# An opening whose first products need the high parts only, and a last output piece stored as 256, 128 and 128 columns

## The chip, the cores and the metric

The kernel runs on one core of a Trainium2 chip. The metric is the device time of one execution in microseconds, lower being better: 796.17 us is the median of three runs of the kernel before (795.9 to 796.85). Engines are named as in the profile: PE is TensorE, PEld its weight loads, DVE is VectorE, ACT is ScalarE, POOL is GpSimd, SP is SyncE, whose queue issues most of the DMAs.

## The reference

A chain of two blocks over x of 256 tokens by 1024 features, all in float32. The first block has a layer with a gated linear recurrence and one with stick-breaking attention, each followed by a gated feed-forward layer; the second has block-sparse attention beside a chunked recurrence, merged by gates. What the change touches is the beginning and the end:

```python
def rmsnorm(x, gain):
    return x * lax.rsqrt(jnp.mean(x * x, axis=-1, keepdims=True) + RMS_EPS) * gain
...
hn = rms_norm(h, mix_norm[0])
u = hn @ lru_w_in + lru_b_in            # the first products: columns 1024.. ("rec") come first
...
ple = (p @ w_ple) * jax.nn.sigmoid(h @ w_ple_gate)
return h + ple                          # 256 x 1024, the output
```

p is 256 tokens by 256, w_ple 256 by 1024. p @ w_ple depends on inputs only, so the kernel computes it at the very start, while x and the first weights still arrive.

## The kernel before, in words

Every large float32 product a @ b is made of three products of fp32r halves: hi x hi, lo x hi and hi x lo, where hi is the operand written as fp32r and lo the remainder. ACT writes the hi of a weight chunk (`split_part`, L1187), DVE subtracts to get lo (L1806 to L1812), PE waits for both counts (`part_ready`, L501 to L503), and SP loads the chunks in order into a ring of four buffers. The order on each engine is written out by hand, engine by engine, with semaphores between them.

**Opening.** SP issues p, w_ple in two halves of 512 columns, the two 128-token blocks of x, and the first chunk of w_in in four parts (L437 to L443). PE turns p (L693) and the gains (L714), and ACT and DVE split p into phi and plo (L1281, L1957). ACT writes the hi of four quarters of w_ple (L1284) in one run and DVE their lo (L1960) in one run; a quarter is 128 rows by 512 columns. `ple_products(n, tiles)` (L697) then makes, per quarter k and per token block, hi x hi, hi x lo and lo x hi in that order, each with 512 moving columns: 12 products for the left half n = 0, six for token block 0 of the right half. Next come 16 turns of the scaled x (`first_transposes`, L674; the token factor is made by ACT L1286, L1289 and DVE L1963 to L1970), and last the six products of token block 1 of the right half (L723). The gain copy (L1972) stands on DVE behind the scaling of token block 0, and PE waits for it before the turns. Then the first chunk of w_in begins (L750): per 128 rows of features six products of 256 columns, for which ACT (`norm_hi`, L1227) and DVE (`norm_lo`, L1832) write hi and lo of the normed x pair by pair. PSUM banks of the opening are named in L123 and L124.

**End.** The last product is h @ w_ple_gate (L1073 to L1090): four chunks in the order of `OUT_ORDER` (L99), two for each half of the output columns. In the last two chunks token block 1 is made as two halves of 256 columns, each in a bank of its own: twelve products per half and chunk. For these products 128 columns of xhi or xlo are the stationary operand and the weight chunk moves:

```python
for half in range(2):
    last = gate_half(c, half)
```

ACT takes the sigmoid of a half (L1786), DVE multiplies it by p @ w_ple and adds it to h (L2685, L2686), and SP stores it (L492). The kernel ends when SP has seen the last store land (L493).

Of the kernel before, what the change touches and what calls it, by code (L numbers as in the profile page):

```python
# [29 lines left out]
P = 128  # L30
S = 256
# [66 lines left out]

OUT_ORDER = ((0, 0), (1, 0), (0, 1), (1, 1))  # L99
# [23 lines left out]
FIRST_BANKS = ((5, 7), (1, 1), (2, 2), (3, 3))  # L123
PLE_BANKS = ((4, 6), (0, 4))  # L124
# [8 lines left out]
def parts_done(c, n):  # L133

    return n if c == 0 else 2 * c + 2 + n
# [34 lines left out]
def build(nc, t, out):  # L170
    ctx = ExitStack()
    with ctx:
# [121 lines left out]
        def cst(name, n=128):  # L294
# [32 lines left out]
        ple_hi_done, ple_lo_done, ple_mm, ple_read, ple_act = map(  # L327
            sem, ("ple_hi_done", "ple_lo_done", "ple_mm", "ple_read", "ple_act"))
# [52 lines left out]
        def _(sp):  # L381
# [111 lines left out]
            sp.wait_ge(y_out, 80)  # L493
# [3 lines left out]
        def _(pe):  # L497
# [21 lines left out]
            def columns_part(c, b, hi, lo, k0, k1, ready, count, k_tiles=DT, cols=S):  # L519

                if k0 == 0 and c:
                    for q in range(cols // S):
                        pe.wait_ge(banks_read, b + q + 1)
                for k in range(k0, k1):
                    if k % (k_tiles // parts(c)) == 0:
                        part_ready(c, k // (k_tiles // parts(c)) + 1)
                    if k % 2 == 0:
                        pe.wait_ge(ready, count + k // 2 + 1)
                    for q in range(cols // S):
                        for m in range(2):  # L530
                            last = product(bank[(b + q) % 4][:, m * S:(m + 1) * S], c % RING,
                                           k * cols + q * S + m * P, hi[:, k, :], lo[:, k, :],
                                           k == 0 and m == 0, k == k_tiles - 1, True)
                if k1 == k_tiles:
                    last.then_inc(chunk_done, 1)
# [138 lines left out]
            def first_transposes(a):  # L674

                for j in range(4):
# [20 lines left out]
            def ple_products(n, *tiles):  # L697

                for k in range(2):
                    pe.wait_ge(ple_lo_done, 2 * n + k + 1)  # L700
                    wh, wl = ple_hi[:, 2 * n + k, :], ple_lo[:, 2 * n + k, :]
                    for a in tiles:
                        dst, rows = bank[PLE_BANKS[n][a]][:, :], slice(a * P, (a + 1) * P)
                        nc.tensor.matmul(dst, phi[:, k, rows], wh, start=k == 0, stop=False)
                        nc.tensor.matmul(dst, phi[:, k, rows], wl, start=False, stop=False)
                        last = nc.tensor.matmul(dst, plo[:, k, rows], wh, start=False, stop=k == 1)
                last.then_inc(ple_mm, 1)

# [40 lines left out]
            pe.wait_ge(ple_act, 1)  # L749
# [311 lines left out]
            def gate_half(c, half):  # L1061

                dst = bank[6 + half][:, 0:S]
                for k in range(4):
                    kk = 4 * OUT_ORDER[c][1] + k
                    xh, xl = xhi[:, kk, P:], xlo[:, kk, P:]
                    wh, wl = (w[:, (c0 + c) % RING, k * WIDE + half * S:k * WIDE + (half + 1) * S] for w in (whi, wlo))
                    nc.tensor.matmul(dst, xh, wh, start=kk == 0, stop=False)
                    nc.tensor.matmul(dst, xh, wl, start=False, stop=False)
                    last = nc.tensor.matmul(dst, xl, wh, start=False, stop=kk == DT - 1)  # L1070
                return last

            for c in range(4):  # L1073
                n, r = OUT_ORDER[c]
                chunk_ready(None, c0 + c)
                for a in range(2):
                    if n and a:
                        for half in range(2):
                            last = gate_half(c, half)
                            if r and half == 0:  # L1080
# [13 lines left out]
        def _(pool):  # L1094
            pool.wait_ge(s_relb, 16)
# [82 lines left out]
        def _(act):  # L1178
# [103 lines left out]
            for n in range(4):  # L1282
# [22 lines left out]
            ple_copy(1, 0, 2)  # L1305
# [6 lines left out]
            ple_copy(0, 1, 1)  # L1312
# [12 lines left out]
            def last_tap(j):  # L1325

                act.wait_ge(chunk_done, STAGES["rec"][0] + j + 5)
                for m in range(2):
                    f = 2 * j + m
                    tap = COL["conv_w"] + 3 * DT + f  # L1330
                    ins = nc.scalar.activation(rc[:, j, m * S:(m + 1) * S], bank[j][:, m * S:(m + 1) * S],
                                               ACT.Identity, bias=conv_bias[:, f:f + 1],
                                               scale=par[:, tap:tap + 1])
                ins.then_inc(tap_ready, 1)
# [434 lines left out]
            for n in range(2):  # L1769
                for c in (2 * n, 2 * n + 1):  # L1770
                    ahead(c0 + c)
                for a in range(2):
# [6 lines left out]
                    if n and a:  # L1779
                        for half in range(2):  # L1780
                            cols = slice(half * S, (half + 1) * S)
                            if half:
                                act.wait_ge(chunk_done, c0 + 3 + 5)
                            else:
                                act.wait_ge(pg_mm, 3)
                            nc.scalar.activation(xg[:, 1, cols], bank[6 + half][:, 0:S], ACT.Sigmoid)\  # L1786
# [7 lines left out]
        def _(dve):  # L1794
# [163 lines left out]
            for n in range(4):  # L1958
# [7 lines left out]
            nc.vector.tensor_scalar(stat[:, 4:5], stat[:, 0:1], 1.0 / D, EPS, ALU.mult, ALU.add).then_inc(ms_ready, 1)  # L1966
            dve.wait_ge(sd_first, 1)
# [58 lines left out]
            def convolve(j):  # L2026
# [6 lines left out]
                for tap in (2, 1, 0):  # L2033
                    marks = []
                    for m in range(2):
# [5 lines left out]
                            out=dst, in0=bank[j][:, m * S:(m + 1) * S - late], scalar=col("conv_w", tap * DT + f),  # L2041
# [635 lines left out]
            for n in range(2):  # L2677
                cols = slice(n * WIDE, (n + 1) * WIDE)
                for a in range(2):
                    if n and a:  # L2680
                        for half in range(2):
                            part = slice(half * S, (half + 1) * S)
                            cols = slice(WIDE + half * S, WIDE + (half + 1) * S)
                            dve.wait_ge(pg_sig, 4 + half)
# [69 lines left out]
```

## Time and profile before

| | before |
|---|---|
| time, median of 3 runs | 796.17 us |
| time of the profiled execution | 797.49 us |
| its span in the trace | 794.9 us |
| PE busy / weight loads busy | 788.3 us (99%) / 684.4 us (86%) |
| DVE / ACT / POOL busy | 596.0 (75%) / 533.7 (67%) / 206.2 us (26%) |
| clock granted to PE over the span | 0.999 of 2.4 GHz |
| bytes moved | 147.40 MB, 185 GB/s on average |

The profiled execution took 2.6 us more than its span, and was 1.32 us above the median of the three runs. Times in the trace count from the span's start. A row of the timeline gives its start in us, its length in us, the engine, the line, the operation, output and inputs, their shapes and how many were merged, and in brackets the idle time before it with what ended it. Neighbouring products on PE overlap in the records, since a product's record ends after the next one began: what one product costs is the step from start to start.

### The profile page before, as it was taken

How to read it: one execution, taken by the hardware profiler on the slowest of the kernel's cores; microseconds unless marked ns; L12 is line 12 of the kernel's file. 1: busy time of each engine (PE TensorE's matmuls, PEld its weight loads, DVE VectorE, ACT ScalarE, POOL GpSimd, SP SyncE). 2: the span in 40 equal slices, each digit the busy share in tenths (PEclk: the TensorE clock that was granted, in tenths of full speed). 3: DMA queues.
4: the chain of work that ended last, by engine and by line, in shares of the span. 5: the costliest groups of instructions: out<-in, count | busy, mean ns of one | idle time of the engine just before them, and what ended most of it. 6: DMA issues, size and time to landing. Idle time of an engine off the chain costs nothing.

```text
span 794.9 us, 11905 instructions
## 1 busy us (share of the span) xinstructions
PE 788.3 (99%) x4409; PEld 684.4 (86%) x4409; DVE 596.0 (75%) x775; ACT 533.7 (67%) x897; POOL 206.2 (26%) x308
## 2 busy tenths in 40 slices
PE   8999999999999999999999999999999999999998
PEld 7999888888888899997888888888999899888887
DVE  6999878666655568996677666546777999998755
ACT  6898398766674576656787766747565966678333
POOL 0140036433321204665235433302100550000000
PEclk9999999999999999999999999999999999999999
DMA  8955679766656636444776666565466355552611
GB/s 278 344 167 162 223 212 296 219 192 204 199 196 187 204 121 205 152 146 137 229 230 195 196 195 191 187 211 168 149 203 196 108 159 185 187 159 90 221 61 53
DMA packets 119228, 147.40 MB, mean 185 GB/s; under 512 B 7283, under 2 KB 89987, under 8 KB 119171
## 3 DMA queue, kind: packets, MB, share of 16 engines
q1 hardware_dynamic: 117795, 144.99, 57.9%
q10 hardware_dynamic: 1376, 1.66, 0.6%
q8 instruction: 35, 0.57, 0.3%
q14 instruction: 22, 0.18, 0.1%
HBM read 145.56 MB, written 2.63 MB: 186 GB/s over the span
## 4 chain that ended last, share of the span: by engine, by line
PE 98%; DMA 1%; DVE 1%; ACT 0%; SPq 0%; issue 0%
PE bank L581 22%; PE bank L583 22%; PE bank L582 22%; PE bank L508 7%; PE bank L510 7%; PE bank L509 7%; PE bank L546 1%; PE bank L515 1%; PE bank L516 1%; PE bank L517 1%; PE bank L946 1%; DMA a_ple_raw<-in_w_ple 1%; PE bank L548 1%; PE bank L608 1%; PE bank L827 1%; PE bank L843 1%
## 5 line engine op out<-in xcount | busy, mean ns | idle before, releaser
L1811 DVE TENSOR_TENSOR wlo<-raw,whi 128x1024 fp32r<-128x1024 f32 (+1 forms) x266 | 323.5, 1256 | 57.4 <-ACT whi L1195 56.3
L1195 ACT ACTIVATE whi<-raw 128x1024 fp32r<-128x1024 f32 (+1 forms) x260 | 258.8, 1047 | 75.4 <-PE bank L583 51.6
L581 PE MATMUL bank<-whi,xboth 128*128 128x512 f32 x464 | 181.9, 392 | 0.3
L583 PE MATMUL bank<-whi,xboth 128*128 128x512 f32 x464 | 180.7, 389 | 0.0
L582 PE MATMUL bank<-wlo,xboth 128*128 128x512 f32 x464 | 180.6, 389 | 0.0
L1153 POOL COPY xg<-sq 32x128 f32<-32x128 f32 x176 | 98.3, 559 | 130.5 <-DVE sq L2173 124.0
L508 PE MATMUL bank<-xboth,whi 128*128 128x256 f32 x400 | 114.2, 285 | 0.0
L510 PE MATMUL bank<-xboth,wlo 128*128 128x256 f32 x400 | 113.2, 283 | 0.0
L509 PE MATMUL bank<-xboth,whi 128*128 128x256 f32 x400 | 113.2, 283 | 0.0
L581 PEld LDWEIGHTS bank<-whi,xboth 128*128 128x128 f32 x464 | 87.1, 188 | 19.4 <-issue 0.8
L583 PEld LDWEIGHTS bank<-whi,xboth 128*128 128x128 f32 x464 | 87.1, 188 | 18.2
L582 PEld LDWEIGHTS bank<-wlo,xboth 128*128 128x128 f32 x464 | 87.1, 188 | 17.6
L508 PEld LDWEIGHTS bank<-xboth,whi 128*128 128x128 f32 x400 | 76.6, 191 | 1.0 <-issue 0.5
L509 PEld LDWEIGHTS bank<-xboth,whi 128*128 128x128 f32 x400 | 76.6, 192 | 0.2
L510 PEld LDWEIGHTS bank<-xboth,wlo 128*128 128x128 f32 x400 | 76.6, 192 | 0.0
L581 PE MATMUL bank<-whi,a_ghi 128*128 128x512 f32 x176 | 68.5, 389 | 0.0
L582 PE MATMUL bank<-wlo,a_ghi 128*128 128x512 f32 x176 | 68.5, 389 | 0.0
L583 PE MATMUL bank<-whi,a_glo 128*128 128x512 f32 x176 | 68.5, 389 | 0.0
L1139 POOL COPY a_w_t<-a_w_blocks 32x384 f32<-32x384 f32 x44 | 46.6, 1059 | 45.9 <-DVE a_w_blocks L2285 42.2
L1473 ACT ACTIVATE xg<-sq 32x128 f32<-32x128 f32 x176 | 54.1, 307 | 2.3
L1115 POOL COPY a_x_part<-a_x_blocks 32x256 f32<-32x256 f32 x32 | 21.0, 657 | 129.6 <-DVE a_x_blocks L1912 128.5
L1462 ACT ACTIVATE a_sg<-bank,stat 128x256 f32<-128x256 f32 x44 | 18.5, 471 | 51.7 <-PE bank L583 51.7
(360 smaller groups left out, 1232.4 us busy)
## 6 DMA issues: line engine op xcount, KB each, us to landing
raw<-in_ffn_w_in SPq DMA_DIRECT2D x176, 256.0 KB, 3.6
raw<-in_w_in SPq DMA_DIRECT2D x48, 512.0 KB, 4.4
raw<-in_ffn_w_out SPq DMA_DIRECT2D x44, 512.0 KB, 4.1
raw<-in_attn_w_qkv SPq DMA_DIRECT2D x24, 512.0 KB, 4.5
raw<-in_lru_w_in SPq DMA_DIRECT2D x14, 512.0 KB, 7.2
raw<-in_lru_w_out SPq DMA_DIRECT2D x8, 512.0 KB, 3.6
raw<-in_attn_w_o SPq DMA_DIRECT2D x8, 512.0 KB, 4.2
raw<-in_w_out SPq DMA_DIRECT2D x8, 512.0 KB, 4.3
```

Of the source, the lines that this page charges most:

```text
L508: nc.tensor.matmul(dst, wh, hi, start=start, stop=False, skip_group_check=shared)
L509: nc.tensor.matmul(dst, wh, lo, start=False, stop=False, skip_group_check=shared)
L510: return nc.tensor.matmul(dst, wl, hi, start=False, stop=stop, skip_group_check=shared)
L581: nc.tensor.matmul(dst, hi, wh, start=start, stop=False)
L582: nc.tensor.matmul(dst, hi, wl, start=False, stop=False)
L583: return nc.tensor.matmul(dst, lo, wh, start=False, stop=stop)
L1115: last = nc.gpsimd.tensor_copy(dst[:, :, :, rows], x_blocks[xn % 2][rows, :, f])
L1139: last = nc.gpsimd.tensor_copy(wt[32 * f:32 * f + 32, :, 32 * r:32 * r + 32], w_blocks[32 * r:32 * r + 32, :, f, :])
L1153: last = nc.gpsimd.tensor_copy(dst[:, :, :, rows], blocks[q % 2][rows, f::4])
L1195: nc.scalar.activation(whi[:, c % RING, part], raw[:, c % RAWS, part], ACT.Copy).then_inc(hi_done, 1)
L1473: last = nc.scalar.activation(dst[:, :, :, rows], blocks[q % 2][rows, f::4], ACT.Copy)
L1811: nc.vector.tensor_tensor(wlo[:, c % RING, part], raw[:, c % RAWS, part], whi[:, c % RING, part].bitcast(F32), ALU.subtract).then_inc(lo_d ...
```

## The change

It does two things. In the opening the products of p are put in another order: the hi x hi products of the left half come first, then lo x hi, and hi x lo last; the first quarter of the right half follows, then the turns of x with the second quarter's products between them. Six turns of each token block come before and the last pair of both after; banks are dealt out anew. ACT writes the fourth quarter's hi after the square of x, DVE writes the third and fourth lo later, the gain copy earlier, and its copy of the first product of p after the scaling of both token blocks. The lo of the first quarter of the first weight chunk is made by POOL in place of DVE. At the end the last output piece, token block 1 of the right half, is made as 256, 128 and 128 columns.

```diff
+LAST_PIECES = ((0, 256), (256, 128), (384, 128))
...
-FIRST_BANKS = ((5, 7), (1, 1), (2, 2), (3, 3))
-PLE_BANKS = ((4, 6), (0, 4))
+FIRST_BANKS = ((5, 3), (1, 1), (2, 2), (6, 6))
+PLE_BANKS = ((4, 6), (7, 0))
+REC_BANKS = (4, 1, 2, 3)
...
-            for half in range(2):
-                cols = slice(WIDE + half * S, WIDE + (half + 1) * S)
-                sp.wait_ge(fin_ready, 4 + half)
+            for piece, (first, width) in enumerate(LAST_PIECES):
+                cols = slice(WIDE + first, WIDE + first + width)
+                sp.wait_ge(fin_ready, 4 + piece)
                 sp.dma_start(out_v[:, 1, cols], h[:, 1, cols]).then_inc(y_out, 16)
...
                 pe.wait_ge(hi_done, parts_done(c, n))
-                pe.wait_ge(lo_dve, parts_done(c, n))
+                if c == 0 and n == 1:
+                    pe.wait_ge(lo_first, 1)
+                else:
+                    pe.wait_ge(lo_dve, parts_done(c, n))
...
+            def ple_products(n, k, x, w, tiles=(0, 1), start=False, stop=False):
+                for a in tiles:
+                    last = nc.tensor.matmul(bank[PLE_BANKS[n][a]][:, :], x[:, k, a * P:(a + 1) * P], w[:, 2 * n + k, :],
+                                            start=start, stop=stop)
+                return last
+
+            def ple_first_half():
+                pe.wait_ge(p_hi, 1)
+                for k in range(2):
+                    pe.wait_ge(ple_hi_done, k + 1)
+                    ple_products(0, k, phi, ple_hi, start=k == 0)
+                pe.wait_ge(p_lo, 1)
+                for k in range(2):
+                    ple_products(0, k, plo, ple_hi)
+                for k in range(2):
+                    pe.wait_ge(ple_lo_done, k + 1)
+                    last = ple_products(0, k, phi, ple_lo, stop=k == 1)
                 last.then_inc(ple_mm, 1)
+
+            def ple_second_half(k, tiles):
+                pe.wait_ge(ple_hi_done, 3 + k)
+                ple_products(1, k, phi, ple_hi, tiles, start=k == 0)
+                ple_products(1, k, plo, ple_hi, tiles)
+                pe.wait_ge(ple_lo_done, 3 + k)
+                last = ple_products(1, k, phi, ple_lo, tiles, stop=k == 1)
+                if k:
+                    last.then_inc(ple_mm, 1)
...
-            pe.wait_ge(p_lo, 1)
-            ple_products(0, 0, 1)
-            ple_products(1, 0)
+            ple_first_half()
+            ple_second_half(0, (0, 1))
             pe.wait_ge(gain_done, 1)
-            first_transposes(0)
-            first_transposes(1)
-            pe.wait_ge(ple_read, 1)
-            ple_products(1, 1)
+            first_transposes(0, 0, 1, 2)
+            ple_second_half(1, (0,))
+            first_transposes(1, 0, 1, 2)
+            first_transposes(0, 3)
+            first_transposes(1, 3)
+            ple_second_half(1, (1,))
...
-            pe.wait_ge(ple_act, 1)
+            pe.wait_ge(ple_read, 1)
             columns_part(c0, b0, xhi, xlo, 0, 1, first_lo, 0)
...
+            def gate_piece(c, piece):
+                first, width = LAST_PIECES[piece]
+                dst = bank[(6, 7, (b0 + 3) % 4)[piece]][:, 0:width]
                 for k in range(4):
...
+            pool.wait_ge(hi_done, 1)
+            nc.gpsimd.tensor_tensor(wlo[:, 0, 0:CHUNK // 4], raw[:, 0, 0:CHUNK // 4], whi[:, 0, 0:CHUNK // 4].bitcast(F32),
+                                    ALU.subtract).then_inc(lo_first, 1)
             pool.wait_ge(s_relb, 16)
@@ -1279,11 +1314,17 @@
+            for n in range(3):
+                ple_split(n)
             act.wait_ge(s_x[0], 16)
             nc.scalar.activation(sq[:, 0:WIDE], h[:, 0, 0:WIDE], ACT.Square, accum_out=stat[:, 0:1]).then_inc(sq_ready, 1)
+            ple_split(3)
...
-            ple_copy(1, 0, 2)
+            ple_copy(0, 1, 1)
...
-            ple_copy(0, 1, 1)
+            ple_copy(1, 0, 2)
@@ -1955,30 +1996,39 @@
+            ple_split(0)
+            ple_split(1)
+            dve.wait_ge(gain_t, 1)
+            nc.vector.tensor_copy(par[:, 0:16], bank[2][:, 0:16]).then_inc(gain_done, 1)
             dve.wait_ge(s_x[0], 16)
...
             nc.vector.tensor_scalar(stat[:, 4:5], stat[:, 0:1], 1.0 / D, EPS, ALU.mult, ALU.add).then_inc(ms_ready, 1)
+            ple_split(2)
             dve.wait_ge(sd_first, 1)
...
             scale_tokens(0)
-            dve.wait_ge(gain_t, 1)
-            nc.vector.tensor_copy(par[:, 0:16], bank[2][:, 0:16]).then_inc(gain_done, 1)
-            dve.wait_ge(ple_mm, 1)
-            nc.vector.tensor_copy(ple[0][:, 0, :], bank[PLE_BANKS[0][0]][:, :]).then_inc(ple_read, 1)
+            ple_split(3)
...
             scale_tokens(1)
-            split_part(0, 0)
+            dve.wait_ge(ple_mm, 1)
+            nc.vector.tensor_copy(ple[0][:, 0, :], bank[PLE_BANKS[0][0]][:, :]).then_inc(ple_read, 1)
             dve.wait_ge(gain_done, 1)
             for j in range(4):
+                if j == 1:
+                    dve.wait_ge(lo_first, 1)
+                    dve.sem_inc(lo_dve, 1)
                 norm_lo(0, j)
```

On ACT and DVE the loops over the last piece go over the three pieces in the same way; each piece has its own sigmoid, product, sum and store.

## Rows read from the trace of the kernel before

**Rows 1.** The page: busy time of the engines, and the chain that ended last.

```profile
PE 788.3 (99%) x4409; PEld 684.4 (86%) x4409; DVE 596.0 (75%) x775; ACT 533.7 (67%) x897; POOL 206.2 (26%) x308
...
PE 98%; DMA 1%; DVE 1%; ACT 0%; SPq 0%; issue 0%
```

**Rows 2.** Waits of PE, whole span: us in total, times, longest.

```profile
PE bank L704 <- DVE a_ple_lo L1960: 1.1, 1, 1.1
PE bank L681 <- DVE par L1972: 0.4, 1, 0.4
```

**Rows 3.** Timeline of the opening, PE and PEld.

```profile
7.40 0.47 PE L704 MATMUL bank<-a_ple_hi,a_phi 128*128 128x512 f32 x1 [1.07 <-DVE a_ple_lo L1960]
7.71 0.40 PE L705 MATMUL bank<-a_ple_lo,a_phi 128*128 128x512 f32 x1
7.94 0.39 PE L706 MATMUL bank<-a_ple_hi,a_plo 128*128 128x512 f32 x1
...
12.12 2.28 PE L681 MATMUL bank<-const,a_scaled 128*128 128x128 f32 x16 [0.37 <-DVE par L1972]
...
17.06 0.28 PE L508 MATMUL bank<-xboth,whi 128*128 128x256 f32 x1
```

**Rows 4.** Timeline of the opening, ACT and DVE.

```profile
5.83 1.14 ACT L1284 ACTIVATE a_ple_hi<-a_ple_raw 128x512 fp32r<-128x512 f32 x2
...
9.19 0.63 ACT L1286 ACTIVATE sq<-h 128x512 f32<-128x512 f32 x1
...
10.38 0.15 DVE L1966 TENSOR_SCALAR stat<-stat 128x1 f32<-128x1 f32 x1
...
10.57 0.29 ACT L1289 ACTIVATE stat<-stat 128x1 f32<-128x1 f32 x1 [0.65 <-DVE stat L1966]
...
11.09 0.88 DVE L1952 TENSOR_SCALAR a_scaled<-h,stat 128x512 f32<-128x512 f32 x2
...
12.76 0.88 DVE L1952 TENSOR_SCALAR a_scaled<-h,stat 128x512 f32<-128x512 f32 x2
...
15.86 0.88 DVE L1852 SCALAR_TENSOR_TENSOR xboth<-bank,par,xboth 128x256 fp32r<-128x256 f32 x2
```

**Rows 5.** Groups by form, DVE and POOL: busy us, mean ns of one.

```profile
L1960 DVE TENSOR_TENSOR a_ple_lo<-a_ple_raw,a_ple_hi 128x512 fp32r<-128x512 f32 x4 | 2.6, 685 | 0.7 <-ACT a_ple_hi L1284 0.7
L2691 DVE TENSOR_TENSOR h<-h,xg 128x512 f32<-128x512 f32 x3 | 2.1, 692 | 0.1
L2686 DVE TENSOR_TENSOR h<-h,xg 128x256 f32<-128x256 f32 x2 | 0.9, 426 | 0.1
L1106 POOL CAST whi<-raw 128x1024 fp32r<-128x1024 f32 x6 | 9.1, 1538 | 28.0 <-PE bank L510 28.0
```

**Rows 6.** Timeline of the end: PE, ACT, SP's queue and DVE.

```profile
788.36 0.28 PE L1068 MATMUL bank<-whi,xboth 128*128 128x256 f32 x1
...
788.56 0.60 ACT L1789 ACTIVATE xg<-bank 128x512 f32<-128x512 f32 x1 [2.12 <-PE bank L583]
...
791.11 0.28 PE L1070 MATMUL bank<-whi,xboth 128*128 128x256 f32 x1
791.43 0.38 ACT L1786 ACTIVATE xg<-bank 128x256 f32<-128x256 f32 x1 [0.99 <-PE bank L1070]
```

**Rows 7.** Timeline of PEld, then PE, around the first product after a pause.

```profile
294.88 0.19 PEld L515 LDWEIGHTS bank<-whi,xboth 128*128 128x128 f32 x1
294.98 0.19 PEld L516 LDWEIGHTS bank<-whi,xboth 128*128 128x128 f32 x1
...
295.10 0.28 PE L516 MATMUL bank<-whi,xboth 128*128 128x256 f32 x1
```

**Rows 8.** The chain in order of time, 128-column products: start us, us, what.

```profile
718.40 0.22 PE bank L979 x2
```

**Rows 9.** DMA issues, stores of the output: KB each, median us to landing.

```profile
out<-h SPq DMA_DIRECT2D x3, 256.0 KB, 2.0
out<-h SPq DMA_DIRECT2D x2, 128.0 KB, 1.8
```

More of the change, by code:

```diff
@@ L530, in columns_part @@
                         for m in range(2):
-                            last = product(bank[(b + q) % 4][:, m * S:(m + 1) * S], c % RING,
+                            last = product(bank[(b + q) % 4 if c else REC_BANKS[0]][:, m * S:(m + 1) * S], c % RING,
                                            k * cols + q * S + m * P, hi[:, k, :], lo[:, k, :],
@@ L672, in keep_clock, with first_transposes @@
                     nc.tensor.matmul(bank[5][:, 0:P], rs[:, 0:P], rs[:, 0:P], start=True, stop=True)
-            def first_transposes(a):
-                for j in range(4):
+            def first_transposes(a, *pairs):
+                for j in pairs:
+                    if j == 3 and a == 0:
+                        pe.wait_ge(ple_act, 1)
                     for m in range(2):
@@ L695, in p_transposes @@
                 last.then_inc(p_t, 1)
-            def ple_products(n, *tiles):
-                for k in range(2):
[L700 to L706, printed above, removed]
-                last.then_inc(ple_mm, 1)
+            def ple_products(n, k, x, w, tiles=(0, 1), start=False, stop=False):
[5 more added lines that the diff above has]
+                pe.wait_ge(p_hi, 1)
+                for k in range(2):
+                    pe.wait_ge(ple_hi_done, k + 1)
[6 more added lines that the diff above has]
+                    last = ple_products(0, k, phi, ple_lo, stop=k == 1)
+                last.then_inc(ple_mm, 1)
+            def ple_second_half(k, tiles):
[6 more added lines that the diff above has]
+                    last.then_inc(ple_mm, 1)
             pe.wait_ge(warm_ready, 1)
@@ L1059, in gate_part @@
                 return last
-            def gate_half(c, half):
-                dst = bank[6 + half][:, 0:S]
+            def gate_piece(c, piece):
+                first, width = LAST_PIECES[piece]
+                dst = bank[(6, 7, (b0 + 3) % 4)[piece]][:, 0:width]
                 for k in range(4):
@@ L1066, in gate_half @@
                     xh, xl = xhi[:, kk, P:], xlo[:, kk, P:]
-                    wh, wl = (w[:, (c0 + c) % RING, k * WIDE + half * S:k * WIDE + (half + 1) * S] for w in (whi, wlo))
+                    wh, wl = (w[:, (c0 + c) % RING, k * WIDE + first:k * WIDE + first + width] for w in (whi, wlo))
                     nc.tensor.matmul(dst, xh, wh, start=kk == 0, stop=False)
@@ L1077, in _ @@
                     if n and a:
-                        for half in range(2):
-                            last = gate_half(c, half)
-                            if r and half == 0:
+                        for piece in range(3):
+                            if r == 0 and piece == 2:
+                                pe.wait_ge(banks_read, b0 + 3 + 1)
+                            last = gate_piece(c, piece)
+                            if r and piece < 2:
                                 last.then_inc(pg_mm, 1)
@@ L1281, in _, with ple_split @@
             nc.scalar.activation(phi[:, :, :].rearrange("p a n -> p (a n)"), bank[1][:, :], ACT.Copy).then_inc(p_hi, 1)
-            for n in range(4):
+            def ple_split(n):
                 act.wait_ge(s_ple[n // 2], 16)
                 nc.scalar.activation(ple_hi[:, n, :], ple_raw[:, n, :], ACT.Copy).then_inc(ple_hi_done, 1)
+            for n in range(3):
+                ple_split(n)
             act.wait_ge(s_x[0], 16)
             nc.scalar.activation(sq[:, 0:WIDE], h[:, 0, 0:WIDE], ACT.Square, accum_out=stat[:, 0:1]).then_inc(sq_ready, 1)
+            ple_split(3)
             act.wait_ge(ms_ready, 1)
@@ L1330, in last_tap @@
                     tap = COL["conv_w"] + 3 * DT + f
-                    ins = nc.scalar.activation(rc[:, j, m * S:(m + 1) * S], bank[j][:, m * S:(m + 1) * S],
+                    ins = nc.scalar.activation(rc[:, j, m * S:(m + 1) * S], bank[REC_BANKS[j]][:, m * S:(m + 1) * S],
                                                ACT.Identity, bias=conv_bias[:, f:f + 1],
@@ L1779, in _ @@
                     if n and a:
-                        for half in range(2):
-                            cols = slice(half * S, (half + 1) * S)
-                            if half:
+                        for piece, (first, width) in enumerate(LAST_PIECES):
+                            if piece == 2:
                                 act.wait_ge(chunk_done, c0 + 3 + 5)
                             else:
-                                act.wait_ge(pg_mm, 3)
-                            nc.scalar.activation(xg[:, 1, cols], bank[6 + half][:, 0:S], ACT.Sigmoid)\
+                                act.wait_ge(pg_mm, 3 + piece)
+                            nc.scalar.activation(xg[:, 1, first:first + width],
+                                                 bank[(6, 7, (b0 + 3) % 4)[piece]][:, 0:width], ACT.Sigmoid)\
                                 .then_inc(pg_sig, 1)
@@ L1957, in _, with ple_split @@
             nc.vector.tensor_tensor(whole(plo), bank[1][:, :], whole(phi).bitcast(F32), ALU.subtract).then_inc(p_lo, 1)
-            for n in range(4):
+            def ple_split(n):
                 dve.wait_ge(ple_hi_done, n + 1)
@@ L2040, in convolve @@
                         ins = nc.vector.scalar_tensor_tensor(
-                            out=dst, in0=bank[j][:, m * S:(m + 1) * S - late], scalar=col("conv_w", tap * DT + f),
+                            out=dst, in0=bank[REC_BANKS[j]][:, m * S:(m + 1) * S - late], scalar=col("conv_w", tap * DT + f),
                             in1=dst, op0=ALU.mult, op1=ALU.add)
@@ L2680, in _ @@
                     if n and a:
[L2681 to L2684, printed above, removed]
+                        for piece, (first, width) in enumerate(LAST_PIECES):
+                            part = slice(first, first + width)
+                            cols = slice(WIDE + first, WIDE + first + width)
+                            dve.wait_ge(pg_sig, 4 + piece)
                             link(nc.vector.tensor_tensor(xg[:, 1, part], xg[:, 1, part], ple[1][:, 1, part], ALU.mult))
```

6 lines of the change are left out of this document (3 added, 3 removed).

## The prediction

> **What bounds the kernel now.** I read the page first: PE is busy for 99% of the span, and the chain that ended last lies on PE for 98% of it [rows 1]. Then the waits of PE: besides the one before its very first instruction there are two, both in the opening, 1.1 us for the first lo part of w_ple and 0.4 us for the gain copy [rows 2]. So three places can change the end: the opening, where PE waits for other engines; the steps of PE's own products; and the piece between the last product and the last store. Weights and the other engines keep ahead of PE everywhere else, so that a microsecond won in the opening or lost in a product arrives at the end in full.
>
> In the opening the first product starts at 7.40 although the hi parts of the first two quarters were written between 5.83 and 6.97 [rows 3, 4]. Later PE reaches the turns of x at 12.12, having waited for the gain copy [rows 3], and the third pair of feature blocks of the first weight chunk starts at 17.06, just behind DVE's lo of the second feature pair (15.86 and 0.88 long, so 16.74) [rows 3, 4]. That last row matters: the third feature block cannot start before that DVE work, however early the products of p are done. At the end, the last product starts at 791.11; then come 0.38 us of ACT, two DVE steps of 0.43 us, the issue and the landing of the store, to the span's end at 794.9 [rows 5, 6].
>
> **The opening, step by step.** The first hi x hi product needs phi and the first hi part, about 6.45, so PE starts at about 6.5, 0.9 us earlier. A product of 512 columns steps by 0.23 (7.71 to 7.94) [rows 3], the first one after a pause by 0.31 (7.40 to 7.71). Twelve make 2.8: done by 9.3; four more of the right half by 10.2. The next two need the third lo part. DVE makes it behind the sum of squares; x's first block is seen at 9.19 by ACT's square, which with the reading of its sum ends at about 9.92; so the small DVE step goes from 10.38 to about 9.97, the lo follows at 10.05 and takes 0.69 [rows 4, 5]. PE waits to 10.8, ends at 11.3. ACT puts one more hi part (0.6 us) between square and root, from 9.9 to 10.5, so the root comes at about 10.4 in place of 10.57, and the scaling of token block 0, now also behind that DVE lo, at about 10.95 in place of 11.09 [rows 4]. PE turns from 11.5, makes two products, gets the fourth lo at about 12.45, the third product ends near 12.9. The square and root of block 1 shift with the first root by 0.2, so its scaling starts at about 12.56 in place of 12.76 [rows 4]. From there the old distances hold: DVE's copy of p's first product now stands where its lo of the first weight quarter stood, 0.69 each [rows 5], and the hi and lo of x come 0.2 earlier.
>
> PE's remaining turns and three products end near 15.0, and the first weight products, which began about 15.6 before (17.06 less two blocks of six steps of 0.12), begin there. After two feature blocks PE is at 16.4, and waits for the second pair's lo at 16.74 - 0.2, plus a little for the extra count on DVE: the third block starts at about 16.62 in place of 17.06. **The opening gains 0.44 us.** Of the 0.64 that PE's products win, 0.2 is left at the lo of x, which is late next. The lower bound of the gain is zero, if x lands later or DVE's order costs what the reorder wins; the upper is 0.64.
>
> GpSimd's subtraction is not in the trace. It starts at about 12.75 and is first needed at 15.0, so 2.2 us hide it. Its nearest row is the cast of 1024 columns, 1.54 us [rows 5]: for 512 columns with two inputs I bound it by half of that, 0.77, and the whole, 1.54, and take 1.1. It costs nothing at either end unless it is held up by more than 0.7. GpSimd's next work waited for a DMA until 18.6 and is not moved. SP's and ACT's DMAs keep their places: nothing is issued later. The waits that were exchanged (for the copies of p's products, for banks) end before PE gets there: ACT's first copy at about 13.2 against 13.7, DVE's copy at 14.05 against 15.0. DVE's wait for GpSimd stands behind the second weight quarter's lo, about 15.6, when that is done.
>
> **The end, step by step.** Removed: in each of the last two chunks, twelve products of 256 columns. Added: twice twelve of 128 columns. The weight loads are not shared, one for each product. A product of 256 columns steps by 0.12: 24 from 788.36 to 791.11, which is 23 steps [rows 6]. The trace holds no fp32r product of 128 columns. From below: going by columns, 512 take 0.23 and 256 take 0.12, so 128 would take 0.067 [rows 3, 6]. From above: a full product of plain float32 with 128 columns, two instructions, 0.22 [rows 8]. Between them stands what the weight load needs. Where a product has no predecessor to hide it, its load starts at 294.88 and the next load only at 294.98, when the first product is really on its way; the second product starts at 295.10 [rows 7]. So a load of 128 columns takes 0.10 to 0.12 before its product can start, and no load starts before the product ahead does. With 256 or 512 columns it lies under the product before; with 128 it does not. One instruction of the float32 pair also takes 0.11 [rows 8]. This is the nearest row in shape, so I take 0.111, with 0.107 and 0.12 as the near ends. Then 48 x 0.111 = 5.33 in place of 24 x 0.12 = 2.87: **PE ends 2.46 us later.**
>
> Won back: the last piece is 128 wide. DVE takes 0.69 for 512 and 0.43 for 256, so 0.29 for 128; two steps save 0.27 [rows 5]. ACT takes 0.60 and 0.38, so 0.28, saving 0.10 [rows 6]. The store lands in 2.0 us for 256 KB and 1.8 for 128 KB, so 1.7 for 64 KB [rows 9], saving 0.1 (between 0 and 0.3). Together **0.47 us.** The added third issue on SP's queue costs nothing: the middle store is issued some 1.3 us, the products of one piece, before the last. Were it still in the way, the store's saving above would be gone. The added wait of PE for the third piece's bank is for a read of the stage before, done long ago.
>
> **The sum.** -0.44 + 2.46 - 0.47 = +1.55 us. The profiled execution took 797.49 and would take 799.0; it stood 1.32 above the median, 796.17, which would become **797.7**. That is +0.19%, and about 0.2% (1.6 us) is what a measurement of this kernel can tell from no change: the forecast sits on the edge, on the slow side. With 0.107 to 0.12 a step and the opening between its bounds, this case gives 797.1 to 798.7.
>
> **Rivals.**
> *Columns alone set the step.* Then a product of 128 columns takes 0.067: 48 make 3.2, PE ends 0.33 later, and the sum is -0.58: 795.6, faster but within the edge. For it: 512 and 256 columns lie on one line with 0.0125 us beside the columns [rows 3, 6]. Against it: the load that begins only with the product ahead [rows 7]. It decides from a step under 0.078, where the whole sum comes out even. The Trainium skill's page "TensorE: Matmul & The Clock Gate", section "Back-to-back issue gap", gives N / 2.4 + 2.5 ns, 56 ns for 128 columns, which would make it 795.1 as an estimate; its section "LDWEIGHTS" gives P / 1.2 ns, about 107 ns for 128 columns, which speaks for the forecast. No row here shows the first with a load before each product.
>
> *A narrow fp32r product costs what a float32 one does.* Then the step is 0.22 [rows 8]: 48 make 10.6, PE ends 7.7 later, and the sum is +6.8: 803.0. For it: the only 128-column products with all 128 rows and weight columns take that, in two instructions. Against it: an fp32r product is a single instruction at both widths seen, and its step shrank with its width.
>
> *GpSimd and DVE get in each other's way.* The subtraction falls on DVE's scaling of token block 1 and its copy (12.56 to 14.05). If either is held for 0.6 us, the lo of x is late by that, the opening loses 0.2 rather than gaining 0.44, and the time is 798.4. For it: DVE's scaling of 512 columns takes 0.48 where a step with two inputs takes 0.69 [rows 4, 5], so the two use memory differently. Against it: no row shows such a delay. The Trainium skill's "GPSIMD Engine Reference" says that GpSimd shares its SBUF interfaces with VectorE, with contention where a DVE instruction uses both ports or has two SBUF inputs; no row here prices it.
>
> **Chances.** Forecast 0.63, half of it beyond the edge (0.31 slower, 0.32 same); columns alone 0.10 (0.09 same, 0.01 faster); the float32 price 0.19, slower; GpSimd in the way 0.06, slower; an opening that gains more than I can see 0.02, faster. Sums: faster 0.03, same 0.41, slower 0.56. The range must leave out no more than 2 in 10: it reaches from 796.6 (the forecast's low end and half the scatter of the three runs) to 803.6 (the float32 price with an opening that gains nothing), over the GpSimd case too, and leaves out the columns.
>
> **What would show it.** Right: the first product near 6.5; two short waits of PE, near 10.5 and 13; the first weight products near 15.0, the third feature block near 16.6; products of 128 columns 0.11 apart, weight loads back to back in the last 5 us; from the last product to the span's end 3.3 us in place of 3.8. Wrong: steps of 0.07 or 0.22 there, a step of DVE or GpSimd between 12.5 and 15 that grew by more than half a microsecond, or a wait of PE after 20 us, which would mean that the time won in the opening was given back.

## The result, and the profile after

The changed kernel takes 797.88 us, the median of 22 runs (797.61 to 799.44), against 796.62 (795.67 to 797.41, 22 runs) of the kernel before beside it. The ratio is 1.0019 [1.0013, 1.0025], which is +1.5 us (+1.0 to +2.0); the two medians differ by 1.26. The forecast was +1.55.

Two points on reading these numbers. The execution profiled before took 797.49, one of the longest of its kernel, and its span was 794.9, where the 73 runs of the kernel before in the experiments below have a median span of 794.1. It is long because x came late in it: ACT's first square, which waits for x, starts at 9.19 there [rows 4], and between 7.98 and 8.83 in all but one of the traces below. And a run's time is its span and some 1.7 to 3.0 us around it, which scatter; so spans compare more sharply than times (those of the experiments and of the changed kernel come from different sets of runs, though). By spans the changed kernel stands at 796.05 (median of its 22 runs), 1.95 above 794.1.

The page of the changed kernel, busy time and the chain that ended last:

```profile
PE 790.9 (99%) x4433; PEld 686.5 (86%) x4433; DVE 596.3 (75%) x776; ACT 533.6 (67%) x898; POOL 207.4 (26%) x309
...
PE 98%; DMA 1%; DVE 1%; SPq 0%; ACT 0%; issue 0%
```

PE's instructions grew by 24: twelve more in each of the two chunks whose token block 1 is cut. (The text ahead calls them the last two chunks. By `OUT_ORDER` they are the second and the fourth, those with the right half of the columns; the count and the sum stay as they were.) PE's busy time grew by 2.6, and the chain lies on PE as before [rows 1].

The waits of PE in the changed kernel (us in total, times, longest):

```profile
PE bank L679 <- DVE rs L1996: 1.1, 1, 1.1
PE bank L690 <- DVE a_scaled L1993: 0.8, 1, 0.8
PE bank L709 <- ACT a_ple_hi L1321: 0.3, 1, 0.3
```

The 1.1 us of [rows 2], for the first lo part of w_ple, are down to 0.3, and the wait for the gain copy is gone. (The 1.1 in the first line is the wait ahead of PE's first instruction of all, which the kernel before has too.) A new wait of 0.8 stands in their place, for DVE's scaling of x. The opening's timeline shows where it comes from:

```profile
6.26 1.17 PE L709 MATMUL bank<-a_ple_hi,a_phi 128*128 128x512 f32 x4 [0.27 <-ACT a_ple_hi L1321]
...
8.50 0.63 ACT L1326 ACTIVATE sq<-h 128x512 f32<-128x512 f32 x1 [0.66 <-DMA h<-in_x]
...
11.75 1.90 DVE L1993 TENSOR_SCALAR a_scaled<-h,stat 128x512 f32<-128x512 f32 x2
12.05 1.31 POOL L1128 TENSOR_TENSOR wlo<-raw,whi 128x512 fp32r<-128x512 f32 x1 [11.61 <-ACT whi L1230]
13.57 0.68 DVE L2026 COPY ple_first<-bank 128x512 f32<-128x512 f32 x1
13.70 0.87 PE L690 MATMUL bank<-const,a_scaled 128*128 128x128 f32 x6 [0.75 <-DVE a_scaled L1993]
15.11 0.28 PE L515 MATMUL bank<-xboth,whi 128*128 128x256 f32 x1
...
16.56 0.36 PE L515 MATMUL bank<-xboth,whi 128*128 128x256 f32 x1
```

DVE's two scalings of token block 1 take 1.90 together; before, the same pair took 0.88 [rows 4]. All of GpSimd's new step (12.05 to 13.36) falls into them. The tile's own view says which of the four scalings grew (shortest, median and longest in ns):

```profile
L1993 DVE TENSOR_SCALAR a_scaled<-h,stat x4: 481/486/1495, 10.2 to 12.2; 128x512 f32<-128x512 f32 x4
```

One, by 1.0 us. It starts at 12.2 and ends 0.3 after GpSimd's step does. PE waits for it at 13.70.

The end, PE first (one piece's change from 256 to 128 columns, and the last product), then PEld, ACT and DVE:

```profile
790.53 0.28 PE L1100 MATMUL bank<-whi,xboth 128*128 128x256 f32 x1
790.65 0.22 PE L1098 MATMUL bank<-whi,xboth 128*128 128x128 f32 x1
790.71 0.28 PE L1099 MATMUL bank<-wlo,xboth 128*128 128x128 f32 x1
790.83 0.27 PE L1100 MATMUL bank<-whi,xboth 128*128 128x128 f32 x1
790.94 0.27 PE L1098 MATMUL bank<-whi,xboth 128*128 128x128 f32 x1
...
793.17 0.28 PE L1100 MATMUL bank<-whi,xboth 128*128 128x128 f32 x1
...
790.65 0.19 PEld L1099 LDWEIGHTS bank<-wlo,xboth 128*128 128x128 f32 x1
790.76 0.19 PEld L1100 LDWEIGHTS bank<-whi,xboth 128*128 128x128 f32 x1
790.88 0.19 PEld L1098 LDWEIGHTS bank<-whi,xboth 128*128 128x128 f32 x1
...
793.48 0.28 ACT L1826 ACTIVATE xg<-bank 128x128 f32<-128x128 f32 x1 [1.06 <-PE bank L1100]
793.79 0.29 DVE L2735 TENSOR_TENSOR xg<-xg,a_ple_second 128x128 f32<-128x128 f32 x1 [0.72 <-ACT xg L1826]
794.12 0.29 DVE L2736 TENSOR_TENSOR h<-h,xg 128x128 f32<-128x128 f32 x1
```

The products of 128 columns step by 0.111, and so do the weight loads. Only the first, behind a product of 256 columns, steps by 0.06 (790.65 to 790.71). From the last product to the span's end it is 796.4 - 793.17 = 3.2 us, where it was 794.9 - 791.11 = 3.8 [rows 6]: 0.56 won back. The stores, by issue (KB each, median us to landing):

```profile
out<-h SPq DMA_DIRECT2D x1, 128.0 KB, 1.8
out<-h SPq DMA_DIRECT2D x2, 64.0 KB, 1.6
```

### The profile page after: what moved, and what is told of

Read it like the earlier page. It is cut to its first block, busy times and chain, and to the rows that moved or that the text cites. A ratio compares the mean times of both kernels' runs of the same rounds, so it can differ in the third digit from the quotient of the medians.

```text
span 796.4 us, 11959 instructions
## 1 busy us (share of the span) xinstructions
PE 790.9 (99%) x4433; PEld 686.5 (86%) x4433; DVE 596.3 (75%) x776; ACT 533.6 (67%) x898; POOL 207.4 (26%) x309
## 4 chain that ended last, share of the span: by engine, by line
PE 98%; DMA 1%; DVE 1%; SPq 0%; ACT 0%; issue 0%
PE bank L588 22%; PE bank L590 22%; PE bank L589 22%; PE bank L515 7%; PE bank L516 7%; PE bank L517 7%; PE bank L553 1%; PE bank L522 1%; PE bank L523 1%; PE bank L524 1%; PE bank L975 1%; DMA h<-in_x 1%; PE bank L555 1%; PE bank L615 1%; PE bank L856 1%; PE bank L872 1%
```

## The experiments

### The end alone, the opening alone

The theory has two halves, so the first pair keeps one each. The end alone takes the opening of before and the three pieces of the change:

```diff
-FIRST_BANKS = ((5, 3), (1, 1), (2, 2), (6, 6))
-PLE_BANKS = ((4, 6), (7, 0))
-REC_BANKS = (4, 1, 2, 3)
+FIRST_BANKS = ((5, 7), (1, 1), (2, 2), (3, 3))
+PLE_BANKS = ((4, 6), (0, 4))
...
-            ple_first_half()
-            ple_second_half(0, (0, 1))
+            pe.wait_ge(p_lo, 1)
+            ple_products(0, 0, 1)
+            ple_products(1, 0)
...
-            pool.wait_ge(hi_done, 1)
-            nc.gpsimd.tensor_tensor(wlo[:, 0, 0:CHUNK // 4], raw[:, 0, 0:CHUNK // 4], whi[:, 0, 0:CHUNK // 4].bitcast(F32),
-                                    ALU.subtract).then_inc(lo_first, 1)
```

> The kernel before with the three-piece end alone; the opening is that of before. Theory (the weight load sets the step of a 128-column product at 0.111 us): 48 such products take the place of 24 of 0.12, PE ends 2.46 later, the narrower last piece gives back 0.5, so 1.9 to 2.0 us slower than before. Rival (the change lost its time in the opening, and the end is even): within 0.4 us of before.

The opening alone takes the changed opening and the two halves of before:

```diff
-LAST_PIECES = ((0, 256), (256, 128), (384, 128))
+LAST_PIECES = ((0, 256), (256, 256))
...
-            sp.wait_ge(y_out, 96)
+            sp.wait_ge(y_out, 80)
...
-                        for piece in range(3):
+                        for piece in range(2):
```

> The changed opening alone; the last piece is two halves again. Theory of the prediction: 0.44 us faster than before. Rival (GpSimd's subtraction holds up DVE's scaling of token block 1, which took 1.90 us for two steps in the changed kernel against 0.88 before): the scaling again takes some 1.9 us, PE waits about 0.7 us for it, and the gain shrinks to between 0 and 0.4, by how early x lands.

Measured. The end alone: 797.8, ratio 1.0022 [1.0012, 1.0031]; median span 796.0, which is 1.9 above the 794.1 of the kernel before. The opening alone: 796.12 against 796.61, ratio 0.9997 [0.9989, 1.0006], median span 794.2. So the end costs the whole of what the change costs, and the opening, which should have won 0.44, wins nothing that the spans show (the ratio's interval by itself would still allow 0.44). Its timeline has the same held scaling as the whole change:

```profile
7.99 0.63 ACT L1326 ACTIVATE sq<-h 128x512 f32<-128x512 f32 x1 [0.51 <-DMA h<-in_x]
...
11.25 1.91 DVE L1993 TENSOR_SCALAR a_scaled<-h,stat 128x512 f32<-128x512 f32 x2
11.55 1.33 POOL L1128 TENSOR_TENSOR wlo<-raw,whi 128x512 fp32r<-128x512 f32 x1 [11.11 <-ACT whi L1230]
...
16.08 0.36 PE L515 MATMUL bank<-xboth,whi 128*128 128x256 f32 x1
```

The third feature block starts 8.09 us after x's square. Two lines of the end alone, whose opening is the one of before, give the other side of the comparison:

```profile
8.34 0.63 ACT L1292 ACTIVATE sq<-h 128x512 f32<-128x512 f32 x1
...
16.26 0.28 PE L511 MATMUL bank<-xboth,whi 128*128 128x256 f32 x1
```

There it starts 7.92 after x's square, and in the profiled execution of before 7.87 after (17.06 less 9.19) [rows 3, 4]. With x as late as there, then, the changed opening loses 0.2.

With an early x it is not x that sets this start in the opening of before. In the end alone PE's last listed wait is the one ahead of the first product, at 7.40, and from there its products run on to the third feature block. Three kernels of the last part below have that opening too. In the one with pieces of 384 and 128 columns x comes earlier still, and the block starts at the same time all but 0.01:

```profile
8.00 0.63 ACT L1292 ACTIVATE sq<-h 128x512 f32<-128x512 f32 x1
...
16.25 0.28 PE L511 MATMUL bank<-xboth,whi 128*128 128x256 f32 x1
```

In the other two x's square starts at 8.83 and 9.73 and the block at 16.71 and 17.60, 7.88 and 7.87 after it. So the opening of before reaches the third feature block at 16.25 or 7.87 after x, whichever is later, and the changed opening some 8.1 after x: 0.2 ahead with x at 8.0, 0.2 behind with x at 9.2. Spans that show no gain fit that.

### Is it the overlap of GpSimd and DVE?

Two kernels keep the opening alone and take the overlap away. In one, GpSimd waits until DVE has scaled x:

```diff
             pool.wait_ge(hi_done, 1)
+            pool.wait_ge(x_scaled, 4)
```

> As the changed opening alone, but GpSimd's subtraction also waits until DVE has scaled both halves of token block 1. Rival of the prediction (the two get in each other's way): the scaling is back at 0.88 us for two steps, PE's 0.7 us wait before the second turns is gone, the third feature block of the first weight chunk starts near 15.7 in place of 16.56, and the kernel is 0.7 to 1.0 us faster than the changed opening alone, 1.0 to 1.4 faster than before. Theory of the prediction (GpSimd costs nothing): no difference from the changed opening alone, as its subtraction was hidden. A third outcome, GpSimd's subtraction now too late: PE waits for it at the first weight product.

In the other, DVE makes that lo part itself, behind its scalings, and GpSimd none:

```diff
-                if c == 0 and n == 1:
-                    pe.wait_ge(lo_first, 1)
-                else:
-                    pe.wait_ge(lo_dve, parts_done(c, n))
+                pe.wait_ge(lo_dve, parts_done(c, n))
...
-            pool.wait_ge(hi_done, 1)
-            nc.gpsimd.tensor_tensor(wlo[:, 0, 0:CHUNK // 4], raw[:, 0, 0:CHUNK // 4], whi[:, 0, 0:CHUNK // 4].bitcast(F32),
-                                    ALU.subtract).then_inc(lo_first, 1)
...
+            split_part(0, 0)
...
-                if j == 1:
-                    dve.wait_ge(lo_first, 1)
-                    dve.sem_inc(lo_dve, 1)
```

> As the changed opening alone, but DVE makes the first quarter's lo behind its scaling of token block 1, and GpSimd makes none. Rival of the prediction (the two get in each other's way): the scaling is back at 0.88, one step of 0.68 is added on DVE, so the hi and lo of x come some 0.3 earlier than with GpSimd's subtraction, and the kernel is 0.2 to 0.4 us faster than the changed opening alone. Theory of the prediction (GpSimd hides the subtraction): 0.6 us slower than the changed opening alone, since DVE's chain to the second feature pair is longer by the 0.6.

Measured. With GpSimd later: 795.76 against 796.61, ratio 0.9991 [0.9982, 0.9999], median span 793.6. With DVE alone: 795.76, ratio 0.9996 [0.9988, 1.0005], median span 793.7. The timeline with GpSimd later:

```profile
8.15 0.63 ACT L1327 ACTIVATE sq<-h 128x512 f32<-128x512 f32 x1 [0.66 <-DMA h<-in_x]
...
11.40 0.88 DVE L1994 TENSOR_SCALAR a_scaled<-h,stat 128x512 f32<-128x512 f32 x2
12.20 0.69 DVE L2027 COPY ple_first<-bank 128x512 f32<-128x512 f32 x1
12.44 1.29 POOL L1129 TENSOR_TENSOR wlo<-raw,whi 128x512 fp32r<-128x512 f32 x1 [12.00 <-DVE a_scaled L1994]
12.97 0.88 DVE L1894 SCALAR_TENSOR_TENSOR xboth<-bank,par,xboth 128x256 fp32r<-128x256 f32 x2
...
15.52 0.36 PE L515 MATMUL bank<-xboth,whi 128*128 128x256 f32 x1
```

The scalings are back at 0.88 for the pair, and the third feature block follows x's square by 7.37, where the opening alone needed 8.09: 0.72 won, and 0.6 of it is found in the span (793.6 against 794.2). That is less than the 0.7 to 1.0 expected, and against the kernel before it is 0.5, not 1.0 to 1.4. The intervals of the two ratios overlap, so it rests on the spans (793.4 to 794.3 here, 793.9 to 794.5 for the opening alone) and the timelines. GpSimd's step lasts 1.29 here and 1.31 to 1.33 there, so it is DVE that waited, not GpSimd. And it now runs beside two kinds of DVE step, the copy of p's product and the writing of xboth, both of which take an operand from a PSUM bank; they last 0.69, and 0.88 for two, which is what they take without GpSimd beside them (0.68 at 13.57 in the whole change, 0.88 in [rows 4]). So in these traces GpSimd did not hold DVE as such; it held a step that reads and writes SBUF alone. The kernel in which DVE subtracts has the same pair at 0.88 (11.52), a lo part of 0.68 more on DVE (12.32), and its third block 7.65 after x's square (15.92 less 8.27). By the spans it is 0.5 faster than the opening alone, where 0.2 to 0.4 was expected; by the ratios the two cannot be told apart.

The Trainium skill bears on this on its page "SBUF — State Buffer", section "SBUF: two separate sides": DVE and GpSimd share one pair of ports by an exclusive lock, which is held for a whole instruction, so that the other engine stops; of DVE's steps this concerns those in a two-port mode or with two SBUF inputs, while DVE's own pair of ports never waits. The traces agree in the main: one step was held for 1.0 us of GpSimd's 1.3, and steps with a PSUM operand were not held at all. That the scaling runs in such a mode no trace shows, and it ended 0.3 after GpSimd's step, where a scaling left alone takes 0.486: by the records it was not stopped to the very end.

### What did the earlier first product win?

The change's opening moves the start of p's products ahead of w_ple's lo parts. To see what that is worth, GpSimd stays late and PE waits for the first lo part, as it did before:

```diff
                 pe.wait_ge(p_hi, 1)
+                pe.wait_ge(ple_lo_done, 1)
```

> The kernel with the later subtraction by GpSimd (the changed opening, the end of before), in which PE's first product waits for the first lo part of w_ple again. Theory (what the opening gains is PE's earlier start): the first product comes 0.6 to 0.7 us later, the third feature block of the first weight chunk starts near 16.1 in place of 15.52, and the kernel is 0.4 to 0.7 us slower than with the later subtraction alone. Rival (the hi and lo of x set when the first weight chunk runs, and PE's start has slack): no difference.

Measured: 796.17 against 795.97, ratio 1.0001 [0.9992, 1.001], median span 794.2. Three lines of its timeline:

```profile
7.08 1.16 PE L709 MATMUL bank<-a_ple_hi,a_phi 128*128 128x512 f32 x4 [1.03 <-DVE a_ple_lo L2005]
...
7.98 0.63 ACT L1328 ACTIVATE sq<-h 128x512 f32<-128x512 f32 x1 [0.64 <-DMA h<-in_x]
...
16.14 0.36 PE L515 MATMUL bank<-xboth,whi 128*128 128x256 f32 x1
```

The first product goes from 6.32 (GpSimd late) to 7.08, and the third feature block from 15.52 to 16.14, although x was 0.17 earlier: 0.62 us, and 0.6 in the span (0.4 by the medians of the times, which come from two sets of runs). So of the 0.76 by which the reordering starts PE earlier, 0.62 arrives once GpSimd takes nothing back.

### What sets the step of a narrow product?

The kernels of this part have the opening of before. In the first two only the widths of the last pieces differ from the end alone. First 256, 192 and 64 columns. If the step follows the columns, 192 and 64 cost as much together as twice 128; if something that doesn't depend on the columns sets it, both widths step alike.

```diff
-LAST_PIECES = ((0, 256), (256, 128), (384, 128))
+LAST_PIECES = ((0, 256), (256, 192), (448, 64))
```

> The kernel before with the end in pieces of 256, 192 and 64 columns. Theory (the weight load sets the step): 0.111 us for 64 columns as for 128, and 0.111 for 192 as well, since 192 columns alone would take 0.0925; PE ends 2.4 us later than before, the narrower last piece gives back 0.65, together 1.7 to 1.9 us slower than before. Rival 1 (columns alone): 0.04 and 0.0925, PE ends 0.3 later, 0.3 faster than before. Rival 2 (a narrow fp32r product is made in two passes, so that 128 columns take the time of 256): 64 columns take about 0.055 to 0.067, 192 columns 0.16 to 0.17, PE ends about 0.3 to 0.5 us earlier than with three pieces of 256, 128 and 128.

Then two pieces, of 384 and 128:

```diff
-LAST_PIECES = ((0, 256), (256, 128), (384, 128))
+LAST_PIECES = ((0, 384), (384, 128))
```

> The kernel before with the end in two pieces of 384 and 128 columns. Theory (a step is the larger of the columns and the weight load): 0.17 for 384 columns, 0.111 for 128, 24 pairs take 6.8 us in place of 5.76, PE ends 1.0 later, the narrower last piece gives back 0.5, together 0.5 us slower than before. Rival (columns alone): the products take what they took, and it is 0.5 us faster than before.

Measured: 797.27 against 795.97, ratio 1.0016 [1.0007, 1.0025], median span 795.45 (+1.35); and 796.53, ratio 1.0008 [0.9999, 1.0017], median span 794.7 (+0.6). The second is as expected. The first lost less than the 1.7 to 1.9 expected: its narrow end gives back more, 2.96 from the last product to the span's end (796.1 less 793.14), 0.83 won where 0.65 was reckoned with, and the rest of the difference is open. The products of the first:

```profile
790.86 0.27 PE L1074 MATMUL bank<-whi,xboth 128*128 128x192 f32 x1
790.97 0.27 PE L1072 MATMUL bank<-whi,xboth 128*128 128x192 f32 x1
...
792.25 0.28 PE L1072 MATMUL bank<-whi,xboth 128*128 128x64 f32 x1
792.36 0.28 PE L1073 MATMUL bank<-wlo,xboth 128*128 128x64 f32 x1
792.47 0.28 PE L1074 MATMUL bank<-whi,xboth 128*128 128x64 f32 x1
```

192 columns and 64 columns both step by 0.11, like 128. The products of 384 columns in the other kernel:

```profile
789.36 0.33 PE L1073 MATMUL bank<-wlo,xboth 128*128 128x384 f32 x1
789.54 0.33 PE L1074 MATMUL bank<-whi,xboth 128*128 128x384 f32 x1
789.71 0.33 PE L1072 MATMUL bank<-whi,xboth 128*128 128x384 f32 x1
```

They step by 0.175, which with 0.12 for 256 and 0.23 for 512 [rows 3, 6] is a line in the columns. So from 256 up the columns set the step, and for 192, 128 and 64 it is 0.11 whatever the width. This excludes the columns alone, a price of 0.22, and two passes, which would have let 64 columns step by about 0.06.

What stays is the weight load, if it is that. The last kernel halves the load and leaves the columns as they are: in the fourth chunk the two narrow pieces load 64 weight columns (tokens 128 to 191 in place of 128 to 255); what these products give for tokens 192 to 255 is left out.

```diff
+                    rows = slice(0, 64) if piece and OUT_ORDER[c][1] else slice(0, P)
+                    d = dst[rows, :]
-                    nc.tensor.matmul(dst, xh, wh, start=kk == 0, stop=False)
+                    nc.tensor.matmul(d, xh[:, rows], wh, start=kk == 0, stop=False, skip_group_check=True)
...
```

> The three-piece end with the opening of before, in which the products of the two 128-column pieces in the fourth chunk load 64 weight columns in place of 128: tokens 192 to 255 get no contribution of the last 512 features in the last 256 output columns, that part is left out. Theory (the load of 128 weight columns is the floor): with half the load the step falls to what 128 columns take, 0.056 to 0.067 us, so the 24 products take 1.3 to 1.6 us in place of 2.7, and it is 1.0 to 1.3 us faster than the three-piece end alone. Rival (a floor for each fp32r product of up to 256 columns, whatever it loads): the step stays 0.111 and the time that of the three-piece end alone.

Measured: 796.79 against 795.94, ratio 1.001 [1.0, 1.002], median span 795.0, which is 1.0 below the end alone. Products, then loads:

```profile
791.60 0.22 PE L1075 MATMUL bank<-wlo,xboth 128*64 128x128 f32 x1
791.66 0.22 PE L1076 MATMUL bank<-whi,xboth 128*64 128x128 f32 x1
791.72 0.23 PE L1074 MATMUL bank<-whi,xboth 128*64 128x128 f32 x1
...
791.66 0.14 PEld L1074 LDWEIGHTS bank<-whi,xboth 128*64 128x64 f32 x1
791.72 0.14 PEld L1075 LDWEIGHTS bank<-wlo,xboth 128*64 128x64 f32 x1
```

With the columns of the moving operand unchanged at 128, the step falls from 0.111 to 0.06. The load of 128 weight columns is the floor, shown by taking half of it away. It is not the amount that a product writes: 64 columns with 128 weight columns make as many values as 128 columns with 64, and step by 0.11. The floor of 64 weight columns itself is not seen, only that it is no more than 0.06: 128 columns step by 0.06 also where no load holds them up (790.65 to 790.71 in the changed kernel), so the columns can set it here. The Trainium skill's page "TensorE: Matmul & The Clock Gate", section "LDWEIGHTS (loading the stationary operand)", gives P / 1.2 ns for a load of P columns, about 107 and 53 ns for 128 and 64; the step of 0.111 agrees with the first, and the second, lying under 0.06, is not tested by any run here.

## Why the prediction was right, and which step failed

**What bounds the kernel: right.** A microsecond at PE goes to the end in full: 0.62 us at the third feature block became 0.6 in the span, and the end alone moved it by 1.9.

**The end: right in mechanism and size.** The step was forecast at 0.111 and is 0.111; 128 columns of weights are the floor, and not one of the two rivals on the step (0.067 and 0.22). The formula behind the 56 ns of the first rival is given by the Trainium skill's page "TensorE: Matmul & The Clock Gate", section "Back-to-back issue gap", for a product by itself, and is said there to be too low for narrow products that each load weights; 0.111 here agrees with that. For the second the prediction called the plain float32 products the only ones with 128 columns and 128 weight columns; the turns of x are such instructions too, and sixteen of them take 1.75 us in the end alone (11.60 to 13.35), 0.11 each. The last products come 2.06 us later in the trace, 2.43 of it the 24 added products, less some 0.4 by which the opening was ahead of the profiled execution of before. Won back were 0.56 rather than 0.47: DVE's two steps take 0.29 each and ACT's 0.28, as forecast, and the store lands in 1.6, not 1.7. 2.43 - 0.56 = 1.87, and the end alone measures 1.9 in the span. SP's third issue cost nothing that shows.

**The opening: the step "It costs nothing at either end unless it is held up by more than 0.7" failed.** It asked whether GpSimd's subtraction would be done in time, and it was, at 13.36 against 15.11. It did not ask whom the subtraction holds meanwhile. That was the third rival, priced with a delay of 0.6 and given 6 in 100; the delay is 1.0, of which 0.72 reached the third feature block. So the forecast's -0.44 is about zero by the spans of the opening alone. With the overlap taken away the working of that part holds: the third feature block was forecast 16.62 with x's square at 9.19, so 7.43 after it, and came 7.37 after it.

Why then did the trace of the whole change look as forecast (first product 6.26 for 6.5, first weight products 15.11 for 15.0, third feature block 16.56 for 16.62)? Because x came 0.69 earlier in that execution than in the one profiled before (8.50 against 9.19), and what x gave, GpSimd took. Two instants that agree are no proof of the steps between them; the list of what would show it wrong had the line that does, a DVE step between 12.5 and 15 that grew by over half a microsecond, and that step, from 12.2 to 13.65, was there.

**The sum.** +1.55 was forecast; the ratio gives +1.5 (+1.0 to +2.0), inside which the spans' +1.95 lies too. That the ratio meets the forecast so closely is in part luck: by the spans the sum was 0.4 too low, which is the opening's term, and what agreement remains belongs to the end's.

**The best version.** The changed opening, with GpSimd's step behind the scalings, and the end of before is the fastest measured: 795.76, ratio 0.9991 to the kernel before, whose interval [0.9982, 0.9999] barely excludes no change; its median span is 0.5 below. The one in which DVE subtracts is as fast by its median, with an interval that includes no change.

## What to carry to other kernels

When a step goes to an idle engine, ask not only when its result is needed but which running step of the neighbour it may hold: here 1.3 us of GpSimd cost DVE 1.0 us on the path, and starting it 0.7 us later (counted from x), beside DVE steps with a PSUM operand, cost nothing. Cutting a product into narrower ones costs nothing extra only while the columns of each piece take longer than its weight load: with 128 weight columns 192, 128 and 64 columns all cost 0.11 us. And before two traces are compared, line them up at an event that neither kernel controls, such as a load's landing: here that difference, 0.7 us, was larger than the effect. But check first that the event sets what is compared: with x early, the opening of before did not wait for it.

## What was not expected of the hardware

An fp32r product with 128 weight columns has a floor of 0.111 us, which 192 columns do not exceed, and with 64 weight columns 128 columns take 0.06. GpSimd's two-input subtraction of 128x512 took 1.27 to 1.33 us where 1.1 was estimated, and it held a DVE scaling of 0.486 us until it took 1.495, while it left DVE steps with a PSUM operand at their usual length.
